# Decoder step on one core: the MLP as two phases of seven block products in place of eight

### What is the reference?

```python
hm = rmsnorm(x, p['g_mlp'])
x = x + jnp.square(jax.nn.relu(hm @ p['w_up'])) @ p['w_down']
...
y_prompt = rmsnorm(xp, g_final)
y_sample = rmsnorm(xs, g_final)
```

### What was edited?

Weights are taken as 2x2 blocks (`A11`, `A21`, `A22`, `A12`: two halves of the output columns, two halves of the inner dimension), the activations as 2x2 blocks too (inner halves, token halves). Each group of four weight pieces is multiplied in seven products of 24 matmuls. Three of the seven use a piece as it is, four use a sum of pieces that VectorE makes; VectorE now also makes all `lo` parts in the MLP, and GpSimd makes none there. The activations' seven combinations `xs` are made once, on entry. In the first phase (32 groups) all hidden rows are computed; their combinations are made on GpSimd (`u_sums`), split, and written to DRAM. In the second phase (32 groups) they are read back by blocks of 1024 hidden rows, and the output is accumulated in SBUF in `D`. The factor of the norm is taken out of the product and applied, squared, at the end (`finish_quads`). The residual is kept in DRAM through both phases. Five `raw` and `lo` slots take the place of four.

The diff, cut to its core (`V` is the vector engine; `u_low`, `c_mid`, `d_fin` and the like each are one VectorE operation):

```diff
-UNITS = U_MLP + FB * (2 * FT + KT)
+QT = FT // 2
+UPG = FB * QT
+DQ = KT // 4
+GROUPS = UPG + FB * DQ
+SEVEN = 7
+DEEP = 5
+XPOS = (0, 2, 1, 3, 4, 5, 6)
+KIND = (1, 3, 5, 4, 2, 0, 6)
+UPOS = (0, 1, 4, 5, 2, 3, 6)
...
+        xs_from = (g_half[0][0], t_new, t_two, t_three, g_half[1][1], g_half[1][0], t_four)
...
+        A11, A21, A22, A12 = range(4)
+        RAW_OF = {0: A11, 5: A12, 6: A22}
...
-            for i in range(1, UNITS // RING):
+            for i in range(1, U_MLP // RING):
                 for s in range(RING):
                     pool.wait_ge(hi_ready, i * RING + (s + 1))
                     nc.gpsimd.tensor_tensor(lo[:, s, :], raw[:, s, :], hi[:, s, :].bitcast(F32), ALU.subtract).then_inc(lo_ready, 1)
+            def u_sums(g):
+                z = g % 2
+                pool.wait_ge(S("m_sq"), 2 * g + 2)
+                nc.gpsimd.tensor_tensor(F[:, z, 4:6, :], F[:, z, 2:4, :], F[:, z, 0:1, :].broadcast_to([P, 2, H2]), ALU.subtract).then_inc(S("m_usum"), 1)
+                pool.wait_ge(S("m_usum"), 3 * g + 1)
+                nc.gpsimd.tensor_tensor(F[:, z, 6, :], F[:, z, 4, :], F[:, z, 3, :], ALU.add).then_inc(S("m_usum"), 1)
+                pool.wait_ge(S("m_usum"), 3 * g + 2)
+                nc.gpsimd.tensor_tensor(F[:, z, 7, :], F[:, z, 6, :], F[:, z, 1, :], ALU.subtract).then_inc(S("m_usum"), 1)
+            for g in range(UPG):
+                u_sums(g)
...
+            def chain(g, i, bank, k0, nk, xhi, xlo, start):
+                n = SEVEN * g + i
+                for k in range(nk):
+                    wh = hi_of(n)[:, (k0 + k) * P:(k0 + k + 1) * P]
+                    wl = lo_of(n)[:, (k0 + k) * P:(k0 + k + 1) * P]
+                    for w, m, a, b in ((wh, xhi, k == 0 and start, False), (wh, xlo, False, False), (wl, xhi, False, k == nk - 1)):
+                        last = nc.tensor.matmul(bank, w, m[:, k, :], start=a, stop=b, skip_group_check=not start)
+                return last
+            def seven_up(g):
+                z = g % 2
+                for i, bank in enumerate((pa(z), pc_(z), pb(z), pd(z), pc_(z), pa(z), pd(z))):
+                    pe.wait_ge(S("m_lo"), SEVEN * g + i + 1)
+                    if g == 0:
+                        pe.wait_ge(S("xl"), at("xl", "m") + i + 1)
+                    if i == 0 and g >= 2:
+                        pe.wait_ge(S("m_a"), g - 1)
+                    if i == 0 and g < 2:
+                        pe.wait_ge(evac, T_O + KT + 2)
+                    if i == 1 and g == 1:
+                        pe.wait_ge(S("m_var"), 1)
+                    if i == 1 and g >= 2:
+                        pe.wait_ge(m_evac, ev(g - 2, "cross"))
+                    if i == 2 and g >= 2:
+                        pe.wait_ge(m_evac, ev(g - 2, "u2"))
+                    if i == 4:
+                        pe.wait_ge(m_evac, ev(g, "w"))
+                    if i == 5:
+                        pe.wait_ge(S("m_t"), g + 1)
+                    if i == 6:
+                        pe.wait_ge(m_evac, ev(g, "c22"))
+                    chain(g, i, bank, 0, UK, xs_hi[i], xs_lo[i], i < 4).then_inc(unit_done, 1)
...
+                for i, bank in enumerate((two_a, two_c, two_b, two_d, two_c, two_a, two_d)):
+                    pe.wait_ge(S("m_lo"), SEVEN * g + i + 1)
+                    if d == 0:
+                        pe.wait_ge(u_first[i // 2], 32 if i < 6 else 16)
+                    elif dq == 0 and i == 0:
+                        pe.wait_ge(u_landed[f % 2], 16 * SEVEN * ((f + 1) // 2))
+                    if i == 0:
+                        pe.wait_ge(S("m_a"), UPG)
+                        if d:
+                            pe.wait_ge(m_evac, ev(g - 1, "a_fin"))
...
+                    for q in range(2):
+                        last = chain(g, i, bank[:, q, :], QT * q, QT, ub[:, f % 2, UPOS[i], 0, :, :], ub[:, f % 2, UPOS[i], 1, :, :], i < 4)
+                    last.then_inc(unit_done, 1)
+            for g in range(UPG):
+                seven_up(g)
+            for g in range(UPG, GROUPS):
+                seven_down(g)
...
+            def relu_square(g):
+                z = g % 2
+                act.wait_ge(m_evac, ev(g, "cross"))
+                act.wait_ge(S("m_a"), g + 1)
+                nc.scalar.activation(F[:, z, 0:4, :], F[:, z, 0:4, :], ACT.Relu).then_inc(S("m_sq"), 1)
+                act.wait_ge(S("m_sq"), 2 * g + 1)
+                nc.scalar.activation(F[:, z, 0:4, :], F[:, z, 0:4, :], ACT.Square).then_inc(S("m_sq"), 1)
+            def u_hi(g):
+                act.wait_ge(S("m_usum"), 3 * g + 3)
+                if g == 0:
+                    act.wait_ge(S("x_spilled2"), 32)
+                    act.wait_ge(S("x_spilled3"), 32)
+                nc.scalar.activation(uh[:, g % 2, :, :], F[:, g % 2, 1:8, :], ACT.Copy).then_inc(S("m_uhi"), 1)
+            def u_store(g):
+                f, j, z = g // QT, g % QT, g % 2
+                act.wait_ge(S("m_uhi"), g + 1)
+                act.dma_start(ud[f, :, :, 0, j, :], uh[:, z, :, :].bitcast(F32)).then_inc(S(f"u_stored{z}"), 16)
+                act.wait_ge(S("m_ulo"), g + 1)
+                act.dma_start(ud[f, :, :, 1, j, :], ul[:, z, 1:8, :].bitcast(F32)).then_inc(S(f"u_stored{z}"), 16)
...
-            residual(U_O, "m", "g_mlp", True)
-            invert(4, T, rstd)
-            t0 += 3 * KT
-            hid = wk(OFF_MISC, 2, T)
-            usq = wk(OFF_SQ, 2, T)
-            per = 2 * FT + KT
-            nc.vector.memset(stg[:, 0, 0:1], 0.0).then_inc(S("ul"), 2)
-            dve.wait_ge(S("ul"), 2)
-            for f in range(0, FB):
-                for j in range(FT // 2):
-                    for s in range(2):
-                        n = 2 * j + s
-                        dve.wait_ge(unit_done, f * per + (U_MLP + 4 * j + 2 * s + 2))
-
-                        nc.vector.scalar_tensor_tensor(out=halves(hid[:, s, :]), in0=gphalf(s), scalar=0.0, in1=halves(rstd[:, :]),
-                                                       op0=ALU.max, op1=ALU.mult).then_inc(evac, 1)
-                        dve.wait_ge(S("uh"), f * FT + (n + 1))
-                        nc.vector.tensor_tensor(ul[:, n, :], usq[:, s, :], uh[:, n, :].bitcast(F32), ALU.subtract).then_inc(S("ul"), 1)
-                if f == FB - 1:
-                    nc.vector.memset(acc[:, :], 0.0).then_inc(S("acc"), 1)
-                for n in range(KT):
-                    dve.wait_ge(unit_done, f * per + n + (U_MLP + 2 * FT + 1))
-                    x = halves(X[:, n, :])
-                    nc.vector.tensor_tensor(x, gphalf(n % 2), x, ALU.add).then_inc(evac, 1)
...
+            def m_sum(g, i):
+                n = SEVEN * g + i
+                if g >= GROUPS:
+                    return
+                low_slot_free(dve, n)
+                if i == 1:
+                    landed(dve, g, A21)
+                    landed(dve, g, A22)
+                    a, b, op = raw_of(4 * g + A21), raw_of(4 * g + A22), ALU.add
+                if i == 2:
+                    landed(dve, g, A11)
+                    dve.wait_ge(S("m_sum"), 4 * g + 1)
+                    a, b, op = sums_of(n - 1), raw_of(4 * g + A11), ALU.subtract
+                if i == 3:
+                    a, b, op = raw_of(4 * g + A21), raw_of(4 * g + A11), ALU.subtract
+                if i == 4:
+                    landed(dve, g, A12)
+                    dve.wait_ge(S("m_sum"), 4 * g + 2)
+                    a, b, op = sums_of(n - 2), raw_of(4 * g + A12), ALU.subtract
+                V.tensor_tensor(sums_of(n), a, b, op).then_inc(S("m_sum"), 1)
+            def m_low(n):
+                if n >= SEVEN * GROUPS:
+                    return
+                if n % SEVEN in RAW_OF:
+                    low_slot_free(dve, n)
+                dve.wait_ge(hi_ready, U_MLP + n + 1)
+                V.tensor_tensor(lo_of(n), source(n), hi_of(n).bitcast(F32), ALU.subtract).then_inc(S("m_lo"), 1)
...
+            def x_low(i):
+                dve.wait_ge(S("xh"), at("xh", "m") + i + 1)
+                V.tensor_tensor(xs_lo[i], xs_from[i], xs_hi[i].bitcast(F32), ALU.subtract).then_inc(S("xl"), 1)
+            def u_two(g):
+                z = g % 2
+                dve.wait_ge(unit_done, U_MLP + SEVEN * g + 3)
+                dve.wait_ge(S("m_t"), g + 1)
+                V.tensor_tensor(u2[:, 0, :], pb(z), u2[:, 0, :], ALU.add).then_inc(m_evac, 1)
+                dve.wait_ge(m_evac, ev(g, "u2"))
+                V.tensor_tensor(w_c, u2[:, 0, :], pc_(z), ALU.subtract).then_inc(m_evac, 1)
...
+                V.tensor_tensor(F[:, z, 3, :], w_c, pd(z), ALU.subtract).then_inc(m_evac, 1)
+            def c_cross(g):
+                z = g % 2
+                dve.wait_ge(unit_done, U_MLP + SEVEN * g + 7)
+                V.tensor_tensor(F[:, z, 0:2, :], u2[:, 0:1, :].broadcast_to([P, 2, H2]), mp[:, 2 * z:2 * z + 2, 0:H2],
+                                ALU.subtract).then_inc(m_evac, 1)
+            def u_low(g):
+                z = g % 2
```

(261 more changed lines are left out.)

260 lines of the change are left out of this document (198 added, 62 removed).

### What did one profiled run look like?

The page is one execution under the profiler, slowest core; times in us unless marked ns, Lnnn a source line. Parts: engine busy times, 40 slices in busy tenths (PEclk is TensorE's granted clock), DMA queues, the critical chain, the costliest instruction groups (busy, mean ns, idle before and its releaser), DMA issues.

```text
span 3251.5 us, 63720 instructions
## 1 busy us (share of the span) xinstructions
PE 3143.5 (97%) x29084; PEld 3077.6 (95%) x29084; DVE 1111.6 (34%) x1397; ACT 811.9 (25%) x1003; POOL 1248.5 (38%) x516
## 2 busy tenths in 40 slices
PE   8999999999888799999899999999999999999997
PEld 8999989999877799888799999999999999999997
DVE  6417964444765523112323212111111212111123
ACT  5432121223111223111223212122222212222221
POOL 6864433333200244322244444444444444444442
PEclk9999999999999899999999999999999999999998
DMA  7663423222300234465422222222222222222222
GB/s 270 216 185 93 104 85 127 90 88 91 106 16 3 94 119 136 157 214 194 178 96 92 92 92 92 91 93 95 92 92 91 91 93 96 93 92 91 91 92 78
DMA packets 146637, 357.60 MB, mean 110 GB/s; under 512 B 22976, under 2 KB 73408, under 8 KB 143680
## 3 DMA queue, kind: packets, MB, share of 16 engines
q1 hardware_dynamic: 111920, 317.53, 29.8%
q10 hardware_dynamic: 34448, 35.99, 3.5%
HBM read 332.34 MB, written 21.13 MB: 109 GB/s over the span
## 4 chain that ended last, share of the span: by engine, by line
PE 90%; DVE 7%; issue 1%; DMA 1%; ACT 1%; ACTq 0%; DVEq 0%
PE gp L1556 81%; DVE work L340 2%; PE gp L941 1%; PE mp L1318 1%; PE mp L1335 1%; PE mp L941 1%; PE gp L1605 1%; DVE work L1172 1%; PE mp L1347 0%; PE mp L1366 0%; DVE work L1219 0%; DVE work L2028 0%; PE mp L1616 0%; DVE work L394 0%; PE mp L526 0%
## 5 line engine op out<-in xcount | busy, mean ns | idle before, releaser
L1536 POOL TENSOR_TENSOR lo<-raw,hi 128x1024 fp32r<-128x1024 f32 x512 | 1248.3, 2442 | 1960.4 <-ACT hi L1688 1939.9
L1556 PE MATMUL gp<-xh,hi 128*128 128x260 f32 x5120 | 1457.4, 285 | 13.2 <-DVE xl L1883 12.1
L1556 PE MATMUL gp<-xh,lo 128*128 128x260 f32 x5120 | 1449.3, 283 | 0.0
L1556 PE MATMUL gp<-xl,hi 128*128 128x260 f32 x5120 | 1445.1, 282 | 0.0
L1688 ACT ACTIVATE hi<-raw 128x1024 fp32r<-128x1024 f32 x516 | 545.9, 1060 | 2060.2 <-PE gp L1556 1993.9
L1556 PEld LDWEIGHTS gp<-xh,hi 128*128 128x128 f32 x5120 | 966.5, 189 | 25.4 <-issue 20.2
L1556 PEld LDWEIGHTS gp<-xl,hi 128*128 128x128 f32 x5120 | 965.7, 189 | 0.7
L1556 PEld LDWEIGHTS gp<-xh,lo 128*128 128x128 f32 x5120 | 966.0, 189 | 0.0
L1556 PE MATMUL gp<-uh,lo 128*128 128x260 f32 x2048 | 578.7, 283 | 0.0
L1556 PE MATMUL gp<-uh,hi 128*128 128x260 f32 x2048 | 578.5, 282 | 0.0
L1556 PE MATMUL gp<-ul,hi 128*128 128x260 f32 x2048 | 576.5, 281 | 0.0
(11 more groups left out here) (332 smaller groups left out, 2069.8 us busy)
## 6 DMA issues: line engine op xcount, KB each, us to landing
raw<-in_w_up SPq DMA_DIRECT2D x128, 512.0 KB, 3.2
raw<-in_w_down SPq DMA_DIRECT2D x128, 512.0 KB, 3.3
raw<-in_w_in SPq DMA_DIRECT2D x100, 512.0 KB, 3.3
raw<-in_w_k SPq DMA_DIRECT2D x32, 512.0 KB, 4.4
raw<-in_w_v SPq DMA_DIRECT2D x32, 512.0 KB, 4.3
raw<-in_w_out SPq DMA_DIRECT2D x32, 512.0 KB, 3.3
raw<-in_w_q SPq DMA_DIRECT2D x32, 512.0 KB, 5.0
work<-in_cache_k SPq DMA_DIRECT2D x32, 512.0 KB, 5.9
```

The lines of the kernel that those rows point to most:

```text
L1536: nc.gpsimd.tensor_tensor(lo[:, s, :], raw[:, s, :], hi[:, s, :].bitcast(F32), ALU.subtract).then_inc(lo_ready, 1)
L1556: last = nc.tensor.matmul(gp[:, par, h, 0:c1 - c0], w, m[:, c0:c1], start=a, stop=b)
```

### How long did it take before?

| what | value |
|---|---|
| three timed executions | 3251.61, 3254.8, 3255.1 us (median 3254.8) |
| span of the profiled execution | 3251.5 us |
| TensorE busy | 3143.5 us, 97% |
| VectorE busy | 1111.6 us, 34% |
| ScalarE busy | 811.9 us, 25% |
| GpSimd busy | 1248.5 us, 38% |
| matmuls | 29,084 |
| read from and written to HBM | 332.34 MB and 21.13 MB |

### What happened to the run time?

Run time went down by 2.6%.

The kernel after took 3169.98 us (median of four, 3168.58 to 3174.82) against 3254.95 us for the kernel before on the same chip: ratio 0.9744, 95% interval 0.973 to 0.9758. It is faster by 85 us; 3130 us had been forecast, with a range of 3090 to 3190 us.

The account below looks back on a forecast made before the run. TensorE was taken to bound the kernel. 3254.8 - 183 (matmuls) + 18 (entry) + 8 (turn) + 15 (group waits) + 15 (last column groups) + 7 (tail) was stated as 3136 us, lowered to 3130; range 3090 to 3190 us.

Parts of the forecast that it names:

- The saving: MLP on TensorE: 1,536 of 12,288 matmuls removed, at 119.4 ns each, take 183 us off the path.
- The entry: Start of the MLP: seven x combinations, three formed only after the last residual tile, leave TensorE short for about 18 us.
- The waits inside the groups: All 64 groups: VectorE needs 17.5 to 19 us of TensorE's 20.05 us per group; 15 us allowed for lost waits.
- It fits, barely: Each group: VectorE's 17.5 to 19 us of work fits in the 20.05 us TensorE takes for 168 matmuls.
- the sums on GpSimd: First-phase (up) groups: GpSimd now works only some 3 us per group.
- Contention between GpSimd and VectorE: First-phase (up) groups: GpSimd's work slows VectorE, adding 1 to 2 us per group.
- The turn to the second phase: Between the phases: the u rows read back cost 8 us.
- The last three column groups: End of the second phase: 7 us of final work on VectorE for each column group, 15 us lost in all.
- The tail: From TensorE's end to the kernel's end: about 22 us before the change, grows by 7 us.
- part of the waits would be won back: Whole kernel: the likeliest case gets back part of the waits, taking the stated sum of 3136 us to 3130 us.

### Why was the prediction right in direction and 40 us too low?

The kernel became faster because 1,536 of the MLP's 12,288 matmuls are gone and TensorE set the pace before and after. With as many matmuls issued as before and all else of the change kept, the kernel took 3311.5 us; with seven products in place of eight it took 3170.0 us. The rest of the change costs 55 us by that comparison (3311.5 against 3256.8 us for the kernel before), and a further 42 us of the 184 us saved are waits that the eighth product's time had covered (184 - 142).

- The saving was forecast as 183 us. The traces give 1,536 x 119.67 ns = 183.8 us. Right.
- The entry, where seven combinations of the activations are made, was forecast at 18 us. TensorE lost 4.4 + 13.5 = 17.9 us there. The size is right, and that it is so close is luck: no working was given for the 18 us, and the loss is made of 9.4 us of waits, some 5 us of matmuls at half the clock, for which the prediction had no term here or anywhere, and some 3 us of the rest.
- The waits inside the groups were forecast at 15 us over both phases, from a comparison of VectorE's work (17.5 to 19 us) with TensorE's time for a group (20.05 us): "It fits, barely". They cost 25.7 + 6.6 = 32.3 us. The step that failed is to take the sum of an engine's work for what a group costs. VectorE's work was about as forecast, 17.2 us in a first-phase group of 20.95 us; in the second phase it was 18.0 us of 20.2, and little was lost. But the sums on GpSimd, put at some 3 us, took 4.7 us and stood in a chain of queues worked off in order: ScalarE's rounding of hidden rows waited for them, the rounding of the seventh product's weights stood behind it, VectorE's low part waited for that, and TensorE for an eviction behind it: 0.31 us ahead of the seventh product, and 0.26 us ahead of the fifth, where a late eviction stood behind a wait for ScalarE and a slowed low part. With a somewhat longer distance between matmuls each group lost 0.85 us. With the weights and the eviction ahead of the hidden rows the group took 20.24 us and the kernel 3143.3 us, 27 us less, with the sums on GpSimd as before. With the sums on VectorE, which then does more, the group took 20.24 us too, and the kernel 3145.1 us.
- Contention between GpSimd and VectorE was priced at 1 to 2 us a group. On VectorE it was 0.55 us (one low part in most groups took 1.77 in place of 1.22 us); on GpSimd a sum of 260 columns took 1.61 us beside VectorE and 0.73 us alone. GpSimd's share did not matter once the order was changed: in the reordered kernel its sums take the same 4.7 us and no gap is left. VectorE's share is open: with the new order only one low part was slowed so, and whether the gap ahead of the fifth product went for this reason or for the order was not tested. The Trainium skill, "SBUF — State Buffer", section "Who interferes with whom", says that a tensor_tensor with both inputs in SBUF contends with GpSimd's reads; the trace agrees (1.77 against 1.22 us). That rule says which operations get longer, not whether anyone waits for them.
- The turn to the second phase was forecast at 8 us and cost 21.4. The step was mis-sized: only the read back was counted. In 60 us there the DMA moved 23 MB at 385 GB/s: the first and the second block's hidden rows, the stores of the last two groups, and the weights. The second block's read held ScalarE at its issue for 12.7 us; moved away by a group, it left the time at 3169.5 us, since the store of group 30, 21.1 us from issue to landing, then held the clearing of the output sums, which the program lets wait for it. With that store queued ahead of three reads as well, it landed 11.8 us after its issue in place of 21.1, the turn lost 14.1 in place of 19.2 us, and the kernel took 3162.6 us. Two waits lay side by side, both beside a busy DMA (374 to 415 GB/s from 2440 to 2480 us; with the read moved away still 386 GB/s up to 2460 us), and taking the one away showed the other. Some 4 of the 21.4 us are matmuls at half the clock.
- The last three column groups were forecast at 15 us. The loss was 16.7 us, in the last two groups. About right in size, though not as forecast: the third of the column groups is finished in the tail, and some 4 us of the loss are matmuls at half the clock behind the waits. The place of the work set it: with the additions of squares behind the next group's low parts the two groups lost 7.1 us, the clock stayed full and the kernel took 3157.0 us.
- The tail was forecast to grow by 7 us and grew by 16.4. The term left out what VectorE still had to do for the column group before the last. Before, the final reciprocal began 4.4 us after TensorE's last product; after, 20.4 us after it, as this timeline of VectorE in the kernel after shows. From the reciprocal on both kernels take 19 us. This is read from the timeline; no run took the leftover work away.

```profile
3126.41 2.32 DVE L2463 TENSOR_TENSOR work<-work 128x2080 f32<-128x2080 f32 x1
3128.76 2.32 DVE L2465 TENSOR_TENSOR work<-work 128x2080 f32<-128x2080 f32 x1
3133.09 1.24 DVE L2469 TENSOR_TENSOR work<-work 128x1040 f32<-128x1040 f32 x1 [2.00 <-ACT work L2183]
...
3135.84 0.70 DVE L2419 TENSOR_TENSOR work<-work,mp 128x520 f32<-128x520 f32 x1
3136.57 2.33 DVE L2463 TENSOR_TENSOR work<-work 128x2080 f32<-128x2080 f32 x1
3138.93 2.33 DVE L2465 TENSOR_TENSOR work<-work 128x2080 f32<-128x2080 f32 x1
3143.25 1.24 DVE L2469 TENSOR_TENSOR work<-work 128x1040 f32<-128x1040 f32 x1 [2.00 <-ACT work L2185]
...
3149.03 3.40 DVE L2575 RECIPROCAL work<-work 128x520 f32<-128x520 f32 x1 [3.07 <-ACT work L2188]
```

TensorE's last product ended at 3128.66 us, while the third column group was still being finished; its squares and additions, then the eviction of the last product (3135.84) and all of the fourth group came behind it.

The prediction's terms add up to 3134.8 us, not to the 3136 us that it states. The last 5 us of the miss are that this was lowered to 3130 on the hope that part of the waits would be won back; no row had shown that. The work ahead of the MLP ended 3.9 us earlier than before, which had not been forecast either and made the miss smaller.

### What carries over to other kernels?

When work is moved from the bounding engine to others, their total busy time against its time is not enough: follow, for each thing that the bounding engine waits for, what stands ahead of it in each queue on the way, and put slow side work (here 4.7 us on GpSimd) where nothing urgent stands behind it. Price the places where the steady course breaks (entry, change of phase, last groups, tail) each by its own chain, with every transfer that is in flight there and every leftover of the step before. A wait that a trace shows at such a place may hide a second one of nearly the same length, and a wait of several microseconds there can bring TensorE's clock down behind it, which adds to the loss.

### What did the runs show of the hardware?

- A DMA issue can hold the engine that makes it. One issue on ScalarE's queue took 9.61 us at the turn, while the 16 DMA engines were busy throughout (374 GB/s from 2440 to 2460 us), where others took 0.3 to 0.5 us, and ScalarE's work behind it did not start. That the full DMA is the reason is inferred from the two standing together. ScalarE's DMA issues in the kernel after:

```profile
2432.34 1.31 ACTq L2110 DMA_DIRECT2D ub<-u_scratch  x3
...
2434.00 0.52 ACTq L2087 DMA_DIRECT2D u_scratch<-uh  x1
...
2438.24 4.24 ACTq L2089 DMA_DIRECT2D u_scratch<-ul  x1
...
2442.78 9.61 ACTq L2110 DMA_DIRECT2D ub<-u_scratch  x1
...
2452.42 3.06 ACTq L2110 DMA_DIRECT2D ub<-u_scratch  x6
```

- The 16 DMA engines moved 415 GB/s in the 20 us from 2460 us on, reads and writes of DRAM together. The Trainium skill, "DMA: Bandwidth & Descriptors", section "Specifications", gives about 358 GB/s as the limit of DRAM for one core and 435 GB/s for the fabric; this stretch lies above the first and under the second.
- GpSimd is slowed beside VectorE as VectorE is beside it: 1.61 us for a sum of 260 columns in most groups, 0.73 and 0.75 us in two places where VectorE happened to wait. With the sums on VectorE, and nothing on GpSimd, no low part took over 1.23 us in the first phase.
- TensorE's granted clock fell to half (1.2 GHz) in or just behind waits of 3.2 to 6.5 us, and 128x260 matmuls then came every 0.218 us in place of 0.120. Where the waits of the last two groups were cut to 2.1 and 2.8 us, it stayed full; but at the turn of the kernel with the sums on VectorE it fell behind a wait of 2.4 us, so the length of one wait does not settle it.
